# Moving side work inside two attention halves and a sparse attention stage: logarithms, turns, head pairs and fuller compression units

### What is the reference?

```python
def first_block(...):                       # two layers
    for l in range(2):
        ...
        o_mla = causal_softmax_attention(q_mla, k_mla, v_mla, mla_scale)   # 8 heads of 96
        o_sb = stick_breaking_attention(q_sb, k_sb, v_sb)                  # 8 heads of 64
        o_mb = moba_attention(q_mb, k_mb, v_mb)                            # 8 heads of 64
        ...

def stick_breaking_attention(q, k, v):
    log_beta = log_sigmoid(z)               # z = q.k / 8
    log_keep = where(past, log_sigmoid(-z), 0)
    later = cumsum(log_keep, reverse=True) - log_keep
    a = where(past, exp(log_beta + later), 0)
    return a @ v

def nsa_shared_kv(h, ...):                  # once, second block, second layer
    kv = (h @ w_kv)                         # six keys and values, 4 groups of 64
    flat = windows_of_32_tokens(kv[0 or 1]) + pe      # 15 windows x 4 groups, 2048 long
    k_c, v_c = gelu(flat @ w1) @ w2         # w1: 2048 x 256, one for keys, one for values
    ...

def nsa_attention(x, ...):                  # 16 heads in 4 groups
    q, gates = x @ w_q                      # 1024 + 48 columns
    o_cmp = masked_softmax(q @ k_c) @ v_c   # 15 compressed keys
    o_slc = masked_softmax(q @ k_s) @ v_s   # all selected here: causal
    o_win = masked_softmax(q @ k_w) @ v_w   # causal
    return (g0 * o_cmp + g1 * o_slc + g2 * o_win) @ w_out
```

### What was edited?

In the attention halves VectorE's last step of the logarithms (`stick_logs`) goes from one or two units behind its copy (`stick_copy`) to right behind it. The second of two neighbouring wide turns goes from one unit behind the first to two or more, on all three engines, and later pieces move by a unit. In the sparse stage the compression weights are laid in tiles of four blocks by 256 columns and taken in 4 units instead of 8 each; the gates take one unit instead of four; the order of units changes, and the first expert unit moves from number 482 to 471. The compressed keys are kept as head pairs, each 128 rows with zeros in the half that is not its own, so that one matmul does two heads (16 instead of 32 matmuls). The rope, doubling and turns of the second causal keys go from the units to the first steps of the own loop, and the compression scores go ahead of that loop.

```diff
-FIRST_EXPERT_UNIT = 482
+FIRST_EXPERT_UNIT = 471
 NSA_UNITS = ...
-    "kv0.0 kv0.1 kv0.2 kv0.3 q0.0 q0.1 q0.2 q0.3 q1.0 q1.1 v.0 v.1 q1.2 v.2 v.3 q1.3 v.4 v.5 kv1.0 v.6 v.7 kv1.1 k.0 k.1 "
-    "kv1.2 k.2 k.3 kv1.3 k.4 kv2.0 k.5 kv2.1 kv2.2 kv2.3 k.6 k.7 gates.0 gates.1 gates.2 gates.3").split())]
+    "kv0.0 kv0.1 kv0.2 kv0.3 q0.0 q0.1 q0.2 q0.3 q1.0 q1.1 v.0 q1.2 v.1 q1.3 v.2 kv1.0 v.3 kv1.1 k.0 kv1.2 k.1 kv1.3 k.2 "
+    "gates.0 k.3 kv2.0 kv2.1 kv2.2 kv2.3").split())]
...
-        kc = mod_a[:, 1280:1280 + CW]
+        kc = mod_a[:, 1280:1280 + 2 * CW].rearrange("p (g o n) -> p g o n", g=NSA_G, o=2)
 TensorE, cmp_scores:
-                    for h in range(NSA_H):
-                        rows_ = slice(h % 2 * HD, h % 2 * HD + HD)
-                        at = (t * NH + h // 2) * N_CMP
-                        mm = e.matmul(ps[:, 4 + h % 2, at:at + N_CMP], qT[rows_, h // 2, t * P:(t + 1) * P],
-                                      kc[rows_, h // 4 * N_CMP:(h // 4 + 1) * N_CMP], start=True, stop=True)
+                    for pair in range(NH):
+                        at = (t * NH + pair) * 2 * N_CMP
+                        mm = e.matmul(ps[:, 4, at:at + 2 * N_CMP], qT[:, pair, t * P:(t + 1) * P],
+                                      kc[:, pair // 2].rearrange("p o n -> p (o n)"), start=True, stop=True)
 TensorE, own_attention:
+                clear(e)
+                cmp_scores(e)
                 chunks_read(e)
-                e.wait_ge(job_act, c.at("job_a"))
-                e.wait_ge(job_dve, c.at("job_d"))
                 for i in range(NSA_STEPS + 2):
+                    if i == 3:
+                        e.wait_ge(job_act, c.at("job_a", 1))
+                        e.wait_ge(job_dve, c.at("job_d", 1))
                     if i < NSA_STEPS:
                         own_scores(e, i)
-                    if i == 0:
-                        clear(e)
-                        cmp_scores(e)
...
+                    if i == 2:
+                        own_key_turns(1)(e)
 TensorE, attention half:
-                at(16, wide_turns(k_cat, 0, MLA_QK, 4))
-                at(17, stick_sums(2))
-                at(18, wide_turns(q_up, 0, MLA_QK, 0))
-                at(19, wide_turns(q_up, 0, MLA_QK, 4))
+                at(17, stick_sums(2), wide_turns(k_cat, 0, MLA_QK, 4))
+                at(19, wide_turns(q_up, 0, MLA_QK, 0))
...
+                at(21, wide_turns(q_up, 0, MLA_QK, 4))
...
-                at(31, wide_turns(mb_qkv, 0, P, 0))
...
+                at(35, wide_turns(mb_qkv, 0, P, 0))
 TensorE, sparse units:
-                        unit(e, (flat_h[w], flat_l[w], CW), 1, i * UROWS, (4 + w,), CMP_HID, i == 0, i == 7)
+                        unit(e, (flat_h[w], flat_l[w], CW), 1, 4 * i, (4 + w,), CMP_HID, i == 0, i == 3, 4)
...
+                    if name == "gates":
+                        unit(e, X, NT, 0, banks, 48, True, True, KB)
 VectorE, attention half:
-                at(2, stick_copy(0))
-                at(4, stick_logs(0), take_modulation)
+                at(2, stick_copy(0), stick_logs(0))
+                at(4, take_modulation)
                 at(6, stick_add(0))
-                at(9, stick_copy(1))
-                at(10, stick_logs(1))
+                at(9, stick_copy(1), stick_logs(1))
...
-                at(15, stick_copy(2))
-                at(16, stick_logs(2), wide_copies(kT, MLA_QK, 0))
-                at(17, wide_copies(kT, MLA_QK, 4))
-                at(18, stick_add(2))
-                at(19, wide_copies(qT, MLA_QK, 0))
-                at(20, wide_copies(qT, MLA_QK, 4), key_rope)
+                at(15, stick_copy(2), stick_logs(2))
+                at(16, wide_copies(kT, MLA_QK, 0))
+                at(18, stick_add(2), wide_copies(kT, MLA_QK, 4), key_rope)
+                at(20, wide_copies(qT, MLA_QK, 0))
 VectorE, sparse stage:
-                at(34, rope_heads_of_tiles(1024, True))
-                at(35, twice(key_twice[1], 1024))
...
-                own_attention(e)
+                own_attention(e, rope_heads_of_tiles(1024, True), twice(key_twice[1], 1024))
```

More of the change, by code:

```diff
@@ L412, in program @@
         cmp_w2_twice = mod_a[:, 576:832]
-        key_twice = [att[:, at:at + 1024].rearrange("p (t n) -> p t n", t=NT) for at in (3072, 4096)]
+        key_twice = [att[:, at:at + 1024].rearrange("p (t n) -> p t n", t=NT) for at in (3072,)] + [proj[:, :, 1536:2048]]
         CH = NH * N_CMP
@@ L967, in merged_turns @@
                     return piece
-                at(-12, sum_modulation)
+                at(-11, sum_modulation)
                 at(-6, stick_ready, wide_turns(sb_qkv, 0, P, 0))
@@ L980, in layer @@
                 at(15, keys_ready, wide_turns(k_cat, 0, MLA_QK, 0))
-                at(16, wide_turns(k_cat, 0, MLA_QK, 4))
-                at(17, stick_sums(2))
-                at(18, wide_turns(q_up, 0, MLA_QK, 0))
-                at(19, wide_turns(q_up, 0, MLA_QK, 4))
+                at(17, stick_sums(2), wide_turns(k_cat, 0, MLA_QK, 4))
+                at(19, wide_turns(q_up, 0, MLA_QK, 0))
                 at(20, stick_outputs(lambda t, h: sb_qkv[:, t, 1024 + h * HD:1024 + (h + 1) * HD]))
-                at(22, source, side_heads(stick_out), side_scores(0, False))
+                at(21, wide_turns(q_up, 0, MLA_QK, 4))
+                at(23, source, side_heads(stick_out), side_scores(0, False))
                 at(24, sum_modulation)
                 at(26, side_turns(0), side_scores(1, False))
+                at(27, sum_modulation)
                 at(29, side_turns(1), side_scores(2, False))
                 at(30, wide_turns(mb_qkv, 512, P, 0))
-                at(31, wide_turns(mb_qkv, 0, P, 0))
                 at(32, side_turns(2))
-                at(33, sum_modulation)
                 at(34, side_outputs(lambda t, h: proj[:, t, h * P + HD:(h + 1) * P], False))
[L995 to L1002, removed]
+                at(35, wide_turns(mb_qkv, 0, P, 0))
+                at(37, side_heads(side_out), side_scores(0, True))
+                at(40, side_turns(0), side_scores(1, True))
+                at(41, sum_modulation)
+                at(43, side_turns(1), side_scores(2, True))
+                at(46, side_turns(2))
+                at(48, side_outputs(lambda t, h: mb_qkv[:, t, 1024 + h * HD:1024 + (h + 1) * HD], True), sum_modulation)
+                at(50, side_heads(side_out))
                 at(54, merged_turns(0))
@@ L1185, in sparse_attention @@
                 at(6, block_turns(0))
[L1186 to L1191, removed]
+                at(11, source)
+                at(14, own_query_turns(0))
+                at(18, own_query_turns(4))
+                at(24, own_key_turns(0))
+                at(26, hidden_turns)
+                at(27, cmp_heads)
                 first_chunk(e, src, X)
@@ L1204, in sparse_attention @@
                         e.wait_ge(evac_dve, c.at("chunk", 1))
-                    unit(e, X, NT, i * UROWS, (2 * side, 2 * side + 1), 48 if name == "gates" else UCOLS, i == 0, i == 3)
-                    if i == 3:
+                    banks = (2 * side, 2 * side + 1)
+                    if name == "gates":
+                        unit(e, X, NT, 0, banks, 48, True, True, KB)
+                    else:
+                        unit(e, X, NT, i * UROWS, banks, UCOLS, i == 0, i == 3)
+                    if i == 3 or name == "gates":
                         c.add("chunk")
@@ L1589, in own_attention @@
             def own_attention(e):
[L1591 to L1596, removed]
+                c.add("score")
+                vec(e)
+                e.activation(cmp_p, cmp_p, ACT.Exp).then_inc(act_ready, 1)
                 def exponentials(i):
@@ L1610, in own_attention @@
                         exponentials(i)
-                    if i == 0:
-                        cmp_exponentials()
                     if i == 2:
@@ L1616, in own_attention @@
                         jobs(e, own_prob_turns(plain, i - 1))
+                    if i == 2:
+                        jobs(e, own_head_turns(plain)[2:4])
                 c.add("score", NSA_STEPS)
@@ L1704, in layer @@
                 at(16, wide_copies(kT, MLA_QK, 0))
-                at(17, wide_copies(kT, MLA_QK, 4))
-                at(19, stick_exponential(2), wide_copies(qT, MLA_QK, 0))
-                at(20, wide_copies(qT, MLA_QK, 4))
-                at(23, turned(0))
+                at(18, wide_copies(kT, MLA_QK, 4))
+                at(19, stick_exponential(2))
+                at(20, wide_copies(qT, MLA_QK, 0))
+                at(22, wide_copies(qT, MLA_QK, 4))
+                at(24, turned(0))
                 at(25, side_exponentials(0, mla, False))
@@ L1712, in layer @@
                 at(31, wide_copies(kT, P, 0))
-                at(32, wide_copies(qT, P, 0))
                 at(33, side_copies(2))
[L1715 to L1721, removed]
+                at(36, wide_copies(qT, P, 0))
```

(89 more changed lines are left out.)

### What does the profiler show before the change?

The page is one execution under the profiler, slowest core; times in us unless marked ns, Lnnn a source line. Parts: engine busy times, 40 slices in busy tenths (PEclk is TensorE's granted clock), DMA queues, the critical chain, the costliest instruction groups (busy, mean ns, idle before and its releaser), DMA issues.

```text
span 2830.6 us, 39691 instructions
## 1 busy us (share of the span) xinstructions
PE 2676.8 (95%) x12900; PEld 2161.0 (76%) x12900; DVE 2113.2 (75%) x2501; ACT 1615.6 (57%) x2109; POOL 21.5 (1%) x39
## 2 busy tenths in 40 slices
PE   7899999988999999999999888999999999999997
PEld 5677778776777787877997666788878878888875
DVE  6765677676666756866546856699989888999998
ACT  3545544455554444444444543577778777777776
POOL 0000000000000000000000000000000000000000
PEclk9999999999999999999999978899999999999999
DMA  8655468665454655644554411899989999999995
GB/s 315 208 163 167 157 225 263 224 194 176 171 164 142 231 180 177 201 145 157 190 181 156 144 38 45 289 360 335 362 310 366 331 349 336 343 355 331 364 353 214
DMA packets 193794, 666.09 MB, mean 235 GB/s; under 512 B 23056, under 2 KB 34960, under 8 KB 193024
## 3 DMA queue, kind: packets, MB, share of 16 engines
q1 hardware_dynamic: 189760, 647.66, 65.6%
q0 software_dynamic: 3904, 16.76, 1.8%
HBM read 663.29 MB, written 1.05 MB: 235 GB/s over the span
## 4 chain that ended last, share of the span: by engine, by line
PE 81%; DVE 9%; ACT 4%; DVEq 2%; issue 2%; DMA 1%; SPq 0%; ACTq 0%
PE ps L467 45%; PE ps L473 22%; DVE wlo L1971 3%; PE ps L487 2%; PE ps L566 2%; ACT whi L1383 1%; PE ps L492 1%; DVE mod_sum L1995 1%; PE ps L1263 1%; DMA ada_raw<-in_w_ada 1%; PE ps L665 1%; PE ps L777 1%; DMA proj<-in_w_ada 1%; PE ps L707 1%; DVEq L2422 0%
## 5 line engine op out<-in xcount | busy, mean ns | idle before, releaser
L1971 DVE TENSOR_TENSOR wlo<-raw,whi 128x1024 fp32r<-128x1024 f32 x709 | 862.2, 1224 | 445.4 <-ACT whi L1383 433.3
L1383 ACT ACTIVATE whi<-raw 128x1024 fp32r<-128x1024 f32 x709 | 746.1, 1059 | 664.4 <-PE ps L473 588.4
L467 PE MATMUL ps<-whi,xh 128*128 128x512 f32 (+3 forms) x1248 | 454.4, 374 | 4.0 <-issue 4.0
L467 PE MATMUL ps<-whi,xl 128*128 128x512 f32 (+3 forms) x1248 | 443.1, 365 | 0.0
L467 PE MATMUL ps<-whi,gathered_hi 128*128 128x512 f32 x896 | 362.6, 405 | 5.3 <-ACT whi L1383 2.8
L467 PE MATMUL ps<-whi,gathered_lo 128*128 128x512 f32 x896 | 356.0, 397 | 0.0
L473 PE MATMUL ps<-wlo,xh 128*128 128x512 f32 (+3 forms) x1248 | 293.9, 362 | 0.0
L473 PE MATMUL ps<-wlo,gathered_hi 128*128 128x512 f32 x896 | 283.3, 397 | 0.1
L467 PEld LDWEIGHTS ps<-whi,xh 128*128 128x128 f32 x1248 | 239.2, 192 | 43.8 <-issue 6.1
L467 PEld LDWEIGHTS ps<-whi,xl 128*128 128x128 f32 x1248 | 239.8, 192 | 36.3 <-issue 1.7
L473 PEld LDWEIGHTS ps<-wlo,xh 128*128 128x128 f32 x1248 | 216.4, 191 | 38.8
(11 more groups left out here) (420 smaller groups left out, 3586.9 us busy)
## 6 DMA issues: line engine op xcount, KB each, us to landing
raw<-in_moe_w_in SPq DMA_DIRECT2D x227, 512.0 KB, 5.1
spare<-in_moe_w_in SPq DMA_DIRECT2D x165, 512.0 KB, 5.4
mod_b<-in_moe_w_out SPq DMA_DIRECT2D x165, 512.0 KB, 5.3
raw<-in_w_ff SPq DMA_DIRECT2D x128, 512.0 KB, 4.3
raw<-in_w_in SPq DMA_DIRECT2D x96, 512.0 KB, 3.5
work<-in_moe_w_in SPq DMA_DIRECT2D x56, 512.0 KB, 5.2
work<-in_moe_w_out SPq DMA_DIRECT2D x56, 512.0 KB, 4.8
ada_raw<-in_w_ada SPq DMA_DIRECT2D x48, 512.0 KB, 4.5
```

The costliest lines, as they stand in the source:

```text
L467: e.matmul(ps[0:lhs[2], banks[t], at:at + width], part[:, k0 + j, t * P:t * P + lhs[2]], whi[:, slot, w], start=first and j == 0 and part ...
L1383: e.activation(whi[:, slot, :], src, ACT.Copy).then_inc(split_hi, 1)
L1971: e.tensor_tensor(wlo[:, slot, :], src, whi[:, slot, :].bitcast(F32), ALU.subtract).then_inc(split_lo, 1)
```

### How fast was the old version?

| what | us |
|---|---|
| median of 3 runs | 2832.63 (2832.41 to 2834.3) |
| profiled execution, its own time | 2832.4 |
| span of that profile | 2830.6 |
| TensorE matmuls busy | 2676.8 (95%) |
| VectorE busy | 2113.2 (75%) |
| ScalarE busy | 1615.6 (57%) |
| mean granted TensorE clock | 0.968 |
| one subtraction of a unit on VectorE | 1.22 |
| one rounding of a unit on ScalarE | 1.06 |

### What was predicted before the run?

TensorE was taken to bound all three places, stopping for vector work due too early or queued too late. Terms: 16 + 7 + 2 - 2 = 23 us, taken down to 21, so 2812 us, range 2797 to 2826.

### Faster or slower?

| | before | after |
|---|---|---|
| median, us | 2832.52 (2828.82 to 2834.30, 4 runs) | 2769.23 (2764.91 to 2774.84, 4 runs) |
| profiled execution, its own time and span, us | 2832.4, 2830.6 | 2774.84, 2772.7 |
| TensorE matmuls busy | 2676.8 (95%) | 2651.6 (96%) |
| mean granted TensorE clock | 0.968 | 0.976 |

The execution that was profiled after the change is the slowest of its four, so differences read from its trace sum to 58 us.

A forecast was written before the change was run, and what follows sets the result against it.

The forecast's parts named there:

- The attention halves' term, 16 us: Attention halves: of 12.5 us of TensorE's waits for logarithms' sums and turn copies, 8 come back per layer, 16 in two.
- The sparse units' term, 7 us and 2 us of clock: Sparse stage before its attention: eleven units fewer spare VectorE 13 us; 7 us of TensorE's waiting return, 2 from the clock.
- The sparse attention's 2 us of loss: Sparse attention: half the compression score matmuls, but key turns, rope and copies in its chain; -1 to +3 us, taken as +2.
- The way to slower: VectorE blocked behind ScalarE's logarithms and rope starves unit ring and chain: halves lose 3 us each, attention 8; about 2847 us.

### Why was the prediction wrong?

The direction was right, but 63 us went where 21 were forecast and 2797 us was the lower bound: the changed kernel took 2769.23 us. The main cause is that the attention halves were sized at 16 us and gave 44.5: with their part of the change alone the kernel took 2788.28 us against 2832.78.

- **The attention halves' term, 16 us: the step that failed.** The forecast counted 12.5 us of TensorE's waits a layer, for the logarithms' sums (matmuls that wait for VectorE's last step of the logarithms) and for VectorE's copies of neighbouring turns (transposes), and expected 8 of them back in each. The mechanism was right: with this part alone TensorE waits for VectorE at neither place. Two sizes were off. First, idle time fell by 26.3 us in the two layers (24.7 and 29.2 to 12.7 and 14.9), not by 16; nothing came back as another wait of that size. Second, the forecast gave the clock no term here. TensorE's busy time for the same matmuls fell by 16.2 us in these stretches, as the granted clock rose from 0.96 in both to 0.98 and 0.99; 26.3 and 16.2 are the 42.5 us by which the stretches are shorter. Length times one less the granted clock fell by about as much, from 26.9 to 9.5 us. In the first layer the sums behind a wait of 4.83 us took 3.78 us; with four matmuls of 128 rows put into the wait they took 1.99. The kernel with these matmuls took 2832.09 us, a ratio of 0.9991 (0.9980 to 1.0003), so the clock's part is an account from the traces, which no time has shown by itself. By the Trainium skill, "TensorE: Matmul & The Clock Gate" (What's actually happening), the throttled state is the default and activity releases it. The traces agree as far as the granted clock between 125 and 141 us was 0.79 with the wait and 0.98 with those matmuls in it; with 18 matmuls of one row of zeros in it the clock stayed at 0.79, though the engine did not stand idle there.
- **Which part.** With the logarithms moved alone the kernel took 2817.06 us, 15.7 less; with the turns and later pieces moved alone 2805.43, 27.4 less. The forecast treated both waits as about equal.
- **The sparse units' term, 7 us and 2 us of clock: right in mechanism and size.** The forecast had eleven weight units less to subtract on VectorE, on which TensorE waits there. TensorE's waits for VectorE in the units fell from 13.7 to 5.5 us, by 8.2, the clock rose from 0.88 to 0.91 over the units, and these took 10.0 us less (90.1 to 80.1). Two runs tell the price of the vector work: with eleven subtractions put back into the changed kernel it took 2788.14 us, and with the same shift of instructions but no such work 2779.15, so 9.0 us. With the work put back the units took 90.3 us, so the key rope and turns that left them, and ScalarE's eleven spared roundings, bring nothing that shows in their length.
- **The sparse attention's 2 us of loss.** The forecast expected key turns and rope inside the attention's chain to cost more than the halved score matmuls save. It did not show: what follows the units in the sparse stage took 102.6 us before, 101.9 after and 102.0 with the vector work put back. Differences this small are below the scatter between profiles, in which an unchanged sparse stage took 192.7 and 196.4 us.
- **What was not foreseen: 7 to 10 us in the experts.** Their work is unchanged, but in the kernel before ScalarE stands still in front of a step of the experts in two rounds, for 4.35 and 3.25 us, the first time waiting for nothing that the profile shows; in the changed kernel no engine does. Moving VectorE's instructions by 22 drains at the start of the changed kernel brought such a stall back on VectorE, 9.0 us in two rounds, and made the experts 8.8 us longer and the kernel 9.9 by the medians (2779.15 us), about 6.5 by the ratios. So this gain comes from where the instructions lie, which the change moved by the way, and not from its work; the forecast had no reason to count on it, and it was luck. By the Trainium skill, "Runtime: NRT & Kernel Launch" (Instruction fetch mechanics), instructions come in blocks of 256, and a taken branch whose target is not held makes the engine wait for a DMA. The traces agree in that VectorE's stall of 5.43 us lies at the loop's branch, and that the queue that fetches instructions carried 56 packets with the stalls and 46 without. They do not give the border exactly: with 16 drains put ahead of ScalarE's program and 22 ahead of VectorE's, the kernel before took 2838.90 us, and VectorE's loop, which then began on a border counted in such blocks, stalled in ScalarE's place.
- **The way to slower** (VectorE held behind ScalarE's logarithm starves the units) did not happen in the attention halves: with their part alone VectorE was busy as long as before, 220.0 against 220.6 us in the first layer's, and TensorE's two long waits for it went.

44.5 us of the attention halves, 9.0 of vector work and 9.9 of the loops' place are 63.4, against 63.3 measured. The last two are differences within one chain of runs, so the sum says only that the kernel with the attention halves alone (2788.28 us) and the changed kernel with the vector work put back (2788.14) took the same time. By the ratios the three are about 46, 10 and 7 us.

### What carries over to other kernels?

Where TensorE is the bound, price a wait by its stretch: its idle time and, beside it, what the busy time of the same matmuls loses to the clock, which here was more than half as much again (16.2 beside 26.3 us). When a change alters the number of instructions ahead of a loop, look in later, untouched stages for stalls with no awaited engine, and tell their time apart by a shift of the instructions alone before it is credited to the change.

### What did the runs show of the hardware?

- TensorE kept occupied was not enough for the clock: 18 bf16 matmuls of one row of zeros took 5.42 us in the wait, and the sums behind them still took 3.78 us, at a granted clock of 0.56 from 132.5 to 137 us. Four float32 matmuls of 128 rows on data took 3.60 us, a gap of 1.40 us followed, and the sums took 1.99. Rows, type and data differ together here.
- Engines stood still at a loop of the experts for 3.25 to 4.56 us each time (5.43 us in the queue for one), in two rounds. 22 drains at the start of VectorE's program brought these stalls into a kernel that had none, and 38 drains moved them from ScalarE to VectorE in another.
